# A hybrid decoder block: x turned and scaled by a diagonal, parameters by columns, first chunk by row halves, softplus on GpSimd

### Which function is being tuned?

```python
def rms_norm(x, g):
    return x * rsqrt(mean(x * x, axis=-1) + 1e-6) * g

u = rms_norm(h, mix_norm_g)
proj = u @ w_in                    # [q | k | v | z | xBC | dt | memory q | gates]
xbc = silu(causal_dwconv(xbc, ssm_conv_w, ssm_conv_b))
xs, bm, cm = split(xbc)            # 2048, 512, 512 columns
dt = softplus(dt_raw + ssm_dt_bias)          # 256 x 32
a_neg = -exp(ssm_A_log)
acs = cumsum(dt * a_neg)                     # the scan's decay, by head
y = ssd_chunked_scan(xs, dt, a_neg, bm, cm, ssm_D)
...
```

### Which lines change?

- x is no longer scaled in rows and transposed. A diagonal of 128 x 128 per token tile holds the scales, and the product of x with it turns and scales at once.
- The parameters come in one transfer, laid out by columns by the host (a broadcast and a copy of weights, no arithmetic); before, eleven transfers, five transposes and eleven VectorE copies brought them.
- Chunk 0 is split and multiplied by halves of its rows; TensorE turns the first token tile and half of the second, does a part of the product, the rest of the turning, and so on. The bank is opened by a product of zeros. The warming products between the turns are gone, and those ahead are 15 instead of 18.
- The turning of dt moves into chunk 1, behind its first half.
- Softplus, all but two first steps and the reciprocal, moves to GpSimd. The fused steps become two each, so 28 steps instead of 19.

```diff
-DT_STEPS = 19
+DT_STEPS = 28
...
     x_nat = place("x_nat", R + 24, [NT, D])
     x_sc = place("x_sc", R + 32, [NT, D])
-    rows_mix = place("rows_mix", R + 40, [P])
+    diag = place("diag", R + 40, [NT, P])
     cols_mix = place("cols_mix", R + 41, [KT])
...
-            sp.dma_start(rows_mix[0:KT, :], rows(mix_norm_g[0])).then_inc(gain_in, 16)
+            sp.dma_start(cols_mix[:], mix_cols).then_inc(gain_in, 16)
...
-            for ks in (slice(0, KT // 2), slice(KT // 2, KT)):
-                sp.dma_start(slot[:, ks, P:CW], first_c[:, ks, :]).then_inc(loaded[0], 16)
+            for n, ks in enumerate((slice(0, KT // 2), slice(KT // 2, KT))):
+                sp.dma_start(slot[:, ks, P:CW], first_c[:, ks, :]).then_inc(second_in[n], 16)
             sp.dma_start(wdt_raw[:], wi[:, DTC:DTC + SHEADS].rearrange("(k p) n -> p k n", p=P)).then_inc(dtw_in, 16)
             load(sp, 0, 1, wi, XC)
 
-            n = TAPS * CONV_T
-            sp.dma_start(rows_conv[0:n, :], up_rows(ssm_conv_w[0])).then_inc(rows_in, 16)
-            sp.dma_start(rows_conv[n:n_conv, :], rows(ssm_conv_b[0])).then_inc(rows_in, 16)
-            sp.dma_start(rows_gate[0:2 * KT, :], rows(ssm_norm_g[0])).then_inc(rows_in, 16)
-            sp.dma_start(rows_gate[2 * KT:3 * KT, :], rows(ffn_norm_g[0])).then_inc(rows_in, 16)
-            sp.dma_start(rows_gate[3 * KT:n_gate, :], rows(mem_norm_g[0])).then_inc(rows_in, 16)
-            sp.dma_start(rows_up01[0:n_up01, :], up_rows(ffn_conv_w[0, 0:2])).then_inc(rows_in, 16)
-            sp.dma_start(rows_up2[0:2 * FT, :], up_rows(ffn_conv_w[0, 2:3])).then_inc(rows_in, 16)
-            sp.dma_start(rows_up2[2 * FT:n_up2, :], rows(ffn_conv_b[0])).then_inc(rows_in, 16)
-            sp.dma_start(skip2[0:n_skip, :], ssm_D[0].rearrange("(c j) -> c j", j=2)).then_inc(skip_in, 16)
-            sp.dma_start(dt_rows[:, 0, :], on_all(ssm_dt_bias[0], SHEADS)).then_inc(dtp_in, 16)
-            sp.dma_start(dt_rows[:, 1, :], on_all(ssm_A_log[0], SHEADS)).then_inc(dtp_in, 16)
+            sp.dma_start(params[:], columns).then_inc(params_in, 16)
             load(sp, 0, 2, wi, XC + CW)
...
-            keep_warm(pe, 18)
+            keep_warm(pe, 15)
+            open_bank(pe, 0)
             pe.wait_ge(const_in, 16)
-            pe.wait_ge(gain_in, 16)
-            pe.transpose(ps[:, 2, 0:KT], rows_mix[0:KT, :], ident[0:KT, 0:KT]).then_inc(mix_turned, 1)
-            for t in range(NT):
-                pe.wait_ge(x_scaled, t + 1)
-                for k in range(KT):
-                    mm = turn(pe, x_sc, k, t, 4 + k // 2)
+            pe.wait_ge(x_in[0], 16)
+            pe.wait_ge(x_in[1], 16)
+
+            def turn_scaled(t, ks):
+
+                pe.wait_ge(diag_set, t + 1)
+                for k in ks:
+                    o = (k % 2) * T + t * P
+                    mm = pe.matmul(ps[:, 4 + k // 2, o:o + P], x_nat[:, t, k * P:(k + 1) * P], diag[:, t, :],
+                                   start=True, stop=True)
                     if t and k % 2:
                         mm.then_inc(x_turned, 1)
-                keep_warm(pe, 4)
-
-            for n, ks in enumerate((range(0, KT // 2), range(KT // 2, KT))):
-                pe.wait_ge(first_lo, n + 1)
-                cols_part(pe, 0, 0, ks, ps[:, 0, 0:T], tok_hi, tok_lo, start=n == 0, stop=n == 1, tiles=(x_lo, 1))
-            pe.wait_ge(lo_ready[0], 2)
-            cols_part(pe, 0, 1, range(KT), ps[:, 0, T:2 * T], tok_hi, tok_lo).then_inc(gemm_done[0], 1)
+
+            def first_part(n, j, ks, tiles=None):
+
+                pe.wait_ge(first_lo, n)
+                return cols_part(pe, 0, j, ks, ps[:, 0, j * T:(j + 1) * T], tok_hi, tok_lo, start=False, stop=False,
+                                 tiles=tiles, skip_group_check=True)
+
+            turn_scaled(0, range(KT))
+            turn_scaled(1, range(KT // 2))
+            first_part(1, 0, range(1), (x_lo, 1))
+            turn_scaled(1, range(KT // 2, KT))
+            first_part(1, 0, range(1, KT // 2), (x_lo, 1))
+            first_part(2, 1, range(KT // 2))
+            first_part(3, 0, range(KT // 2, KT), (x_lo, 1))
+            first_part(4, 1, range(KT // 2, KT)).then_inc(gemm_done[0], 1)
 
             pe.wait_ge(wdt_rest, 1)
             pe.wait_ge(wdt_lo_s, 1)
@@ -616,23 +609,16 @@
                 mm = pe.matmul(ps[:, 4, 0:T], wdt_both[:, k, :], tok_lo[:, k, :], start=False, stop=k == KT - 1)
             mm.then_inc(dt_mm, 1)
 
-            pe.wait_ge(rows_in, 16 * 8)
-            pe.wait_ge(skip_row, 1)
-            at = 0
-            for src, n in ((rows_conv, n_conv), (rows_gate, n_gate), (rows_skip, n_skip), (rows_up01, n_up01),
-                           (rows_up2, n_up2)):
-                mm = pe.transpose(ps[:, 3, at:at + n], src[0:n, :], ident[0:n, 0:n])
-                at += n
-            mm.then_inc(rows_turned, 1)
-
-            pe.wait_ge(fold_set, 1)
-            pe.wait_ge(dt_copied, 1)
-            for t in range(NT):
-                mm = pe.matmul(ps[:, 6, t * SHEADS:(t + 1) * SHEADS], dt_raw[0:2 * SHEADS, t * P:(t + 1) * P],
-                               fold[0:2 * SHEADS, :], start=True, stop=True)
-            mm.then_inc(dt_turned, 1)
-
-            gemm_cols(pe, 0, 1, tok_hi, tok_lo)
+            def turn_dt():
+
+                pe.wait_ge(fold_set, 1)
+                pe.wait_ge(dt_copied, 1)
+                for t in range(NT):
+                    mm = pe.matmul(ps[:, 6, t * SHEADS:(t + 1) * SHEADS], dt_raw[0:2 * SHEADS, t * P:(t + 1) * P],
+                                   fold[0:2 * SHEADS, :], start=True, stop=True)
+                mm.then_inc(dt_turned, 1)
+
+            gemm_cols(pe, 0, 1, tok_hi, tok_lo, between=turn_dt)
...
-            act.wait_ge(mix_ready, 1)
-            for j in range(KT // 2):
+            halves_k = slice(0, KT // 2), slice(KT // 2, KT)
+
+            def first_split(j, n, done):
+                act.wait_ge((second_in if j else first_in)[n], 16)
+                act.activation(part_of(w_hi, j)[:, halves_k[n]], part_of(w_raw, j)[:, halves_k[n]],
+                               ACT.Copy).then_inc(done, 1)
+
+            def tokens_hi(j):
                 act.wait_ge(x_turned, j + 1)
                 for k in (2 * j, 2 * j + 1):
                     act.activation(tok_hi[:, k, :], ps[:, 4 + j, (k % 2) * T:(k % 2 + 1) * T], ACT.Copy,
                                    scale=cols_mix[:, k:k + 1]).then_inc(x_hi, 1)
-            act.wait_ge(loaded[0], 32)
-            act.activation(part_of(w_hi, 1), part_of(w_raw, 1), ACT.Copy).then_inc(hi_ready[0], 1)
+
+            first_split(0, 0, first_hi)
+            first_split(0, 1, first_hi)
+            act.wait_ge(gain_in, 16)
+            tokens_hi(0)
+            tokens_hi(1)
+            first_split(1, 0, first_hi)
+            tokens_hi(2)
+            tokens_hi(3)
+            first_split(1, 1, hi_ready[0])
...
+            dve.wait_ge(const_in, 16)
             for t in range(NT):
                 dve.wait_ge(x_rstd, t + 1)
-                dve.tensor_scalar(x_sc[:, t, :], x_nat[:, t, :], stat[:, t:t + 1], None, ALU.mult).then_inc(x_scaled, 1)
-            dve.wait_ge(mix_turned, 1)
-            dve.tensor_copy(cols_mix[:], ps[:, 2, 0:KT]).then_inc(mix_ready, 1)
-            for n, ks in enumerate((slice(0, KT // 2), slice(KT // 2, KT))):
-                dve.wait_ge(first_hi, n + 1)
-                dve.tensor_tensor(part_of(w_lo, 0)[:, ks], part_of(w_raw, 0)[:, ks],
-                                  part_of(w_hi, 0)[:, ks].bitcast(F32), ALU.subtract).then_inc(first_lo, 1)
-            dve.wait_ge(mix_ready, 1)
-            for k in range(KT):
-                dve.wait_ge(x_hi, 2 * (k // 2) + 2)
-                dve.scalar_tensor_tensor(tok_lo[:, k, :], ps[:, 4 + k // 2, (k % 2) * T:(k % 2 + 1) * T],
-                                         cols_mix[:, k:k + 1], tok_hi[:, k, :].bitcast(F32), ALU.mult,
-                                         ALU.subtract).then_inc(x_lo, 1)
+                dve.tensor_scalar(diag[:, t, :], ident, stat[:, t:t + 1], None, ALU.mult).then_inc(diag_set, 1)
+
+            def first_split_lo(j, n, done):
+                ks = slice(n * KT // 2, (n + 1) * KT // 2)
+                dve.tensor_tensor(part_of(w_lo, j)[:, ks], part_of(w_raw, j)[:, ks],
+                                  part_of(w_hi, j)[:, ks].bitcast(F32), ALU.subtract).then_inc(done, 1)
+
+            def tokens_lo(ks):
+                for k in ks:
+                    dve.wait_ge(x_hi, 2 * (k // 2) + 2)
+                    dve.scalar_tensor_tensor(tok_lo[:, k, :], ps[:, 4 + k // 2, (k % 2) * T:(k % 2 + 1) * T],
+                                             cols_mix[:, k:k + 1], tok_hi[:, k, :].bitcast(F32), ALU.mult,
+                                             ALU.subtract).then_inc(x_lo, 1)
+
+            dve.wait_ge(first_hi, 1)
+            first_split_lo(0, 0, first_lo)
+            dve.wait_ge(gain_in, 16)
+            tokens_lo(range(KT // 2))
```

(149 more changed lines are left out.)

### What does the profiler show before the change?

How to read it: one execution, slowest core, us unless ns; L and a number is a source line. 1 busy time by engine, 2 the same in 40 slices (tenths; PEclk the granted TensorE clock), 3 DMA queues, 4 the chain that set the end, 5 groups by cost and what they waited for, 6 DMA issues and landing times.

```text
span 694.9 us, 11575 instructions
## 1 busy us (share of the span) xinstructions
PE 684.8 (99%) x4554; PEld 623.8 (90%) x4554; DVE 494.0 (71%) x627; ACT 371.4 (53%) x458; POOL 9.9 (1%) x23
## 2 busy tenths in 40 slices
PE   9999999999999999999999999999999999999996
PEld 5999999999999989899888888788899999999994
DVE  5895979697876556677755655466569777777795
ACT  6557786767564554554634334333466555555552
POOL 1000000000100000000000000000000000000001
PEclk9999999999999999999999999999999999999999
DMA  8768676669535345445566755565535555555521
GB/s 241 225 197 291 189 240 178 225 198 349 154 107 186 126 168 187 146 125 171 191 202 201 264 181 182 183 211 182 181 104 200 181 181 181 185 189 184 197 94 60
DMA packets 98397, 129.18 MB, mean 186 GB/s; under 512 B 5410, under 2 KB 72507, under 8 KB 97851
## 3 DMA queue, kind: packets, MB, share of 16 engines
q1 hardware_dynamic: 98363, 128.70, 57.0%
HBM read 127.59 MB, written 2.67 MB: 187 GB/s over the span
## 4 chain that ended last, share of the span: by engine, by line
PE 97%; DVE 1%; ACT 0%; issue 0%; POOL 0%; POOLq 0%; DVEq 0%; ACTq 0%
PE ps L361 30%; PE ps L362 30%; PE ps L363 30%; PE ps L403 1%; PE ps L674 1%; PE ps L409 1%; PE ps L675 1%; PE ps L659 1%; PE ps L694 0%; PE ps L711 0%; DVE tok_lo L1262 0%; PE ps L702 0%; PE ps L814 0%; PE ps L713 0%; PE ps L693 0%
## 5 line engine op out<-in xcount | busy, mean ns | idle before, releaser
L333 DVE TENSOR_TENSOR w_lo<-w_raw,w_hi 128x2048 fp32r<-128x2048 f32 x108 | 246.9, 2287 | 91.9 <-ACT w_hi L329 91.8
L329 ACT ACTIVATE w_hi<-w_raw 128x2048 fp32r<-128x2048 f32 x108 | 206.3, 1911 | 101.4 <-PE ps L363 97.7
L361 PE MATMUL ps<-tok_hi,w_hi 128*128 128x256 f32 x864 | 247.0, 286 | 0.7 <-DVE w_lo L1266 0.5
L362 PE MATMUL ps<-tok_lo,w_hi 128*128 128x256 f32 x864 | 244.4, 283 | 0.0
L363 PE MATMUL ps<-tok_hi,w_lo 128*128 128x256 f32 x864 | 244.4, 283 | 0.0
L361 PEld LDWEIGHTS ps<-tok_hi,w_hi 128*128 128x128 f32 x864 | 165.6, 192 | 3.3 <-issue 2.0
L362 PEld LDWEIGHTS ps<-tok_lo,w_hi 128*128 128x128 f32 x864 | 165.7, 192 | 0.4
L363 PEld LDWEIGHTS ps<-tok_hi,w_lo 128*128 128x128 f32 x864 | 165.6, 192 | 0.0
L361 PE MATMUL ps<-w_hi,tok_hi 128*128 128x512 f32 x128 | 50.1, 391 | 0.0
L362 PE MATMUL ps<-w_lo,tok_hi 128*128 128x512 f32 x128 | 49.9, 390 | 0.0
L363 PE MATMUL ps<-w_hi,tok_lo 128*128 128x512 f32 x128 | 49.8, 389 | 0.0
(11 more groups left out here) (279 smaller groups left out, 1016.6 us busy)
## 6 DMA issues: line engine op xcount, KB each, us to landing
w_raw<-w_in SPq DMA_DIRECT2D x94, 512.0 KB, 4.8
w_raw<-w_ffn_up SPq DMA_DIRECT2D x44, 512.0 KB, 4.4
w_raw<-w_ffn_down SPq DMA_DIRECT2D x22, 512.0 KB, 3.9
w_raw<-w_mem_kv SPq DMA_DIRECT2D x16, 512.0 KB, 4.4
w_raw<-w_br_ssm SPq DMA_DIRECT2D x16, 512.0 KB, 4.8
acs_b<-acs_d SPq DMA_DIRECT2D x4, 1024.0 KB, 6.7
w_raw<-w_br_attn SPq DMA_DIRECT2D x8, 512.0 KB, 5.0
w_raw<-w_br_mem SPq DMA_DIRECT2D x8, 512.0 KB, 4.6
```

What stands on the lines that cost most here:

```text
L329: act.activation(w_hi[:, s, :], w_raw[:, s, :], ACT.Copy).then_inc(hi_ready[s], 1)
L333: dve.tensor_tensor(w_lo[:, s, :], w_raw[:, s, :], w_hi[:, s, :].bitcast(F32), ALU.subtract).then_inc(lo_ready[s], 1)
L361: pe.matmul(o, a[0], b[0], start=start, stop=False, **kw)
L362: pe.matmul(o, a[0], b[1], start=False, stop=False, **kw)
```

### How long did it take before?

| what | value |
|---|---|
| time, median of 3 runs (range) | 696.34 us (696.0 to 697.25) |
| profiled execution, its time / span of the core | 696.68 us / 694.9 us |
| TensorE matmul busy | 684.8 us, 99% |
| VectorE, ScalarE, GpSimd busy | 494.0 us (71%), 371.4 us (53%), 9.9 us (1%) |
| chain that ended last | TensorE 97%, VectorE 1% |
| low part of a chunk of weights, VectorE (L333) | 108 times, mean 2287 ns |
| high part of a chunk of weights, ScalarE (L329) | 108 times, mean 1911 ns |

### What happened to the run time?

Slower: a run takes 1.4% more time than it did.

The changed kernel takes 706.21 us (median of four runs, 705.89 to 706.77), against 696.17 us before (median of four, 695.85 to 697.25). The ratio is 1.0138, 95% interval 1.0125 to 1.0150: 10 us slower. The span grows from 694.9 to 704.2 us.

What follows compares the result with a forecast made beforehand. TensorE, busy 99% of the span, bounds the kernel; 1.6 us sooner at the decay sums, it stands 3 us for softplus, gives the 1.6 us back and loses 1.5 us more: 697.8 us, range 694.7 to 700.4.

Steps and rivals of the forecast that it cites:

- the direction: Sign of the whole change: slower 0.48, same 0.30, faster 0.22.
- TensorE standing 3 us for softplus: At the decay sums: they start near 38.8 us, TensorE gives its 1.6 us back and loses 1.5 us more.
- The gain of the front: Before the decay sums: TensorE 1.6 us sooner, at 35.7 instead of 37.36 us; first chunk 0.9 us, parameter transposes 0.8 us.
- The start of GpSimd's chain: Dt turned near 23.2 us; VectorE's two steps, weight split, convolution and reciprocal then end near 29.2 us.
- The length of GpSimd's chain: Softplus on GpSimd: 24 steps hanging on one another, 0.39 us a step with handover, 9.4 us.
- The clock: Granted clock falling in TensorE's 3 us wait would make about 700.5 us; no row shows such a wait.
- VectorE's freed 4 us lie off the path: VectorE, relieved by the change: its freed 4 us were claimed to lie off the path.

### Why was the prediction wrong: the direction held, the size did not?

**Main cause.** Forecast were 697.8 us, with TensorE standing 3 us for softplus and the clock full; measured were 706.2 us. Softplus went from VectorE to GpSimd, and TensorE, which is nearly full everywhere else, then waited 7.9 us for it in the decay sums and ran at half clock for 6.3 us afterwards. The decay sums started 6.5 us late (43.74 instead of 37.20 us) and the clock cost 2.9 us more; that is 9.4 us of the measured 10.0 us. With softplus put back on VectorE and all else kept, the kernel took 696.8 us instead of 706.2 us; with softplus on GpSimd as the only change, 704.7 us against 696.4 us.

**The gain of the front: near, up to the decay sums.** Forecast was that TensorE would reach them 1.6 us sooner, 0.9 us of it from the first chunk and the rest from the transposes of parameters that went. Between the two traces the last product ahead of them moved from 37.08 to 35.57 us, 1.5 us; the end of the first chunk had moved by 0.9 us. But the traced execution of the kernel before was a late one: with the same old front and only softplus moved, that product started at 36.67 us, which leaves 1.1 us. And the reason given was not the whole one. The forecast put the gain down to the split of the turned x and of the weights; the old front also began to turn x only when its 18 warming products were through, at 7.96 us, 0.9 us after the first scaled tile was ready. How much the three warming products fewer gave was not tested.

**The start of GpSimd's chain: right.** Turned dt, weight split, convolution and reciprocal were forecast to end near 29.2 us, and ended at 28.8 us.

**The length of GpSimd's chain: the first term that was missized.** 24 steps at 0.39 us, 9.4 us, were forecast; from 28.93 to 43.60 us they took 14.7 us. The price of a free step was nearly right (0.32 us on two inputs, 0.37 us with a scalar, 0.08 us to the next, so about 0.43 us a step and 10.3 us in all), and partly by luck: the one row it was taken from had 0.396 us for a scalar step on a single column, and the 63 columns more and the handover were given no time at all. The rest, 4.4 us, is nearly all in two instructions that took 2.17 and 2.53 us (4.1 us more than two free ones), because VectorE ran a weight split of 2.2 us at the time; 0.3 us more are in a square of 0.62 us. With the second split held back until softplus was done, the product of 2.53 us took 0.32 us, softplus was ready 2.4 us sooner and the kernel took 703.6 us instead of 706.2 us. For the first split the cause is read from the overlap alone. The forecast summed GpSimd by itself and never laid it beside what VectorE does in those 10 us.

The Trainium skill, "SBUF — State Buffer", section "Who interferes with whom", says that a VectorE instruction with two inputs in SBUF contends with a GpSimd instruction that reads SBUF, and calls the port pair that the two share an exclusive lock. The trace agrees for the weight splits (2.17 and 2.53 us instead of 0.32 us) and for the square beside VectorE's product of 128 x 512 (0.62 us). It does not for the six short instructions of VectorE's convolution, which read two tiles of SBUF as well: GpSimd's scalar steps took 0.42 instead of 0.37 us in them, its products 0.32 us as ever, and the six 2.80 instead of 2.46 us. There the two slowed each other a little and neither stood for the other's length.

For the free step the Trainium skill has a figure too: the "GPSIMD Engine Reference", section 3.1, puts a two-input GpSimd instruction at about 2.6 cycles of 1.2 GHz an element. That makes an estimate of 0.14 us for 64 elements; the trace has 0.32 us for the whole instruction, so more than half of a step this short is not spent on its elements.

**The clock: the second term, named but left out of the sum.** The forecast put a fall of the clock in the wait at about 700.5 us, 2.7 us above its sum, and left it out of its range, as no row showed such a wait. It came: TensorE's last product was at 35.6 us, the granted clock fell to 1.2 GHz between 39 and 40 us, and 2.4 GHz was back at 50.0 us. With products of zeros in the wait the clock stayed full and the kernel took 703.5 us, 2.7 us less, so the price was right. The Trainium skill, "TensorE: Matmul & The Clock Gate", section "What's actually happening", says that the throttled clock is the default and that activity releases it; the trace agrees, by the fall in a wait of 7.9 us and the return under load. The two terms are coupled: at the forecast length of 3 us the wait would have ended at 38.8 us, and the clock was still full until 39 us; the 5 us that were missed carried the wait past the fall.

**"VectorE's freed 4 us lie off the path": not so with the new front.** Seen from the measured kernel it held, since TensorE waited for GpSimd. But with softplus back on VectorE the kernel took 696.8 us, not the 694.8 us that a front 1.6 us faster should give (696.4 less 1.6). TensorE waited 0.7 us for VectorE's split and 0.2 us for its convolved tiles: the same VectorE had stood 2.8 us for dt, which the change turns later, and was 0.8 us behind its place of before. With dt turned ahead of chunk 1 again those waits went (695.9 us), and with 1.8 us of VectorE's steps left out the kernel took 695.1 us, 1.35 us under the one before. So VectorE is close behind TensorE up to 48 us, and taking work from it was a sound aim; GpSimd was the wrong place for a chain that TensorE waits for.

**What stays open.** The medians lie 10.0 us apart, the spans of the two traces 9.3 us; the profiled execution of the kernel before took 696.68 us, 0.5 us more than its median, which is most of the difference. With softplus back on VectorE the kernel was 0.3 us ahead at the convolved tiles (47.1 against 47.4 us) and 0.2 us behind at the first scores (192.1 against 191.9 us). About half of that half microsecond is one more wait of TensorE for VectorE's convolved tiles, 0.2 us at 86.6 us; where the rest went stays open. The turning of x by a diagonal, the single transfer, the row halves and the warming products were not taken apart from one another.

### What carries over to other kernels?

Before a chain of short dependent steps goes to an idle engine, count it by that engine's own steps, and lay it over VectorE's timeline: here each weight split of 2.2 us held the GpSimd step that fell in it until the split had ended. Ask where the result is awaited, and how long the bottleneck engine will stand there, for a long wait of TensorE was paid for twice here, in the wait and in the clock after it. And when the bottleneck engine is made faster in one stage, look at once at how far the next engine is behind it.

### What did the runs show of the hardware that was not expected?

- A weight split of VectorE (128 x 2048, two inputs) of 2.2 us held GpSimd's instruction in all the runs with softplus on GpSimd. One of them had started 0.08 us before the split (34.68 and 34.76 us) and stood all the same. A GpSimd step with one input stood as well: 2.07 us, from 24.12 us to 0.24 us after the end of the split that began at 23.66 us. With only softplus moved, the same step began 1.5 us into its split (23.89 and 22.37 us) and took 1.01 us, again to 0.24 us after the split's end.
- Back under load, TensorE ran at half clock for 6.3 us after a wait of 7.9 us. In the kernel with the split held back the wait was 5.7 us and in the one with only softplus moved 5.5 us, and the clock still fell, near 40 us in both. It was full again some 5.3 and 4.4 us after TensorE resumed.
